# Small loads moved in a block's queue, and one weight piece's low half moved behind the last gated part

## What was changed

The router's weights and biases and the norm gains (five loads) are issued in the recurrence, the router's into constants no longer used. The first layer's vectors are issued behind the chunk in slot 9, into the room of the attention's output, and one 0.5 MB row of an expert's down weights directly behind them instead of behind chunk 6. Each layer turns its vectors at its own entry, where VectorE copies them straight from PSUM; before, they were turned one stage ahead and kept in a copy. The low half of mix piece 3 is taken behind the loop over the gated parts instead of inside it after the third part.

```diff
--- before.py
+++ after.py
@@ -299,7 +299,6 @@
     for j in range(4):
         use(("att", j), j)
         use(("rwkv", j), 4 + j)
-    use("rows", 2)
     for i in range(4):
         for h in range(2):
             use(("out", i, h), 2 * i + h)
@@ -1015,6 +1014,14 @@
     def rec_sync(sp):
         sp.wait_ge(dve_made, made("operands", 1))
         load_gate(sp, m, a, 2)
+        for q in (U_CUM, U_CUM + 1):
+            sp.wait_ge(filled[q % REC_BANKS], q // REC_BANKS + 1)
+        for name, c0, c1 in (("group", 0, 4), ("expert", 4, 4 + N_EXP)):
+            sp.dma_start(m.router_w[:, :, c0:c1], a[f"w_{name}_router"][0].rearrange("(c p) n -> p c n", p=P)
+                         ).then_inc(m.router_in, 16)
+            sp.dma_start(m.router_b[:, c0:c1], a[f"b_{name}_router"].to_broadcast([P, c1 - c0])
+                         ).then_inc(m.router_in, 16)
+        sp.dma_start(m.gain_rows[:, :], a["norm2_gain"][0].rearrange("(p c) -> p c", p=P)).then_inc(m.router_in, 16)
         for g in range(3, WHOLE + 2):
             sp.wait_ge(m.gate_done, 2 * (g - 2))
             load_gate(sp, m, a, g)
@@ -1659,25 +1666,20 @@
         sp.wait_ge(m.gate_lo, 4)
         load_mix_piece(sp, m, a, 2)
         load_expert_chunk(sp, m, a, 2)
-        load_rows(sp, m, a, 0)
-        sp.wait_ge(branch_lo_done, 2)
-        for name, c0, c1 in (("group", 0, 4), ("expert", 4, NL)):
-            sp.dma_start(m.router_w[:, :, c0:c1], a[f"w_{name}_router"][0].rearrange("(c p) n -> p c n", p=P)
-                         ).then_inc(m.router_in, 16)
-            sp.dma_start(m.router_b[:, c0:c1], a[f"b_{name}_router"].to_broadcast([P, c1 - c0])
-                         ).then_inc(m.router_in, 16)
-        sp.dma_start(m.gain_rows[:, :], a["norm2_gain"][0].rearrange("(p c) -> p c", p=P)).then_inc(m.router_in, 16)
+        def load_extra_row(f):
+
+            src = a["w_expert_down"][0, CHUNKS[EXTRA][1]].rearrange("(p c) n -> p c n", p=P)
+            sp.dma_start(m.extra_rows[f], src[:, f, :]).then_inc(m.first_rows[f], 16)
+
         for i in range(RING, MIX_PIECES):
             sp.wait_ge(split_lo, i - RING + 1)
             load_mix_piece(sp, m, a, i)
             if i == RING + 1:
                 sp.wait_ge(m.gate_done, 2 * GATES)
                 load_expert_chunk(sp, m, a, TOP)
-        def load_extra_row(f):
-
-            src = a["w_expert_down"][0, CHUNKS[EXTRA][1]].rearrange("(p c) n -> p c n", p=P)
-            sp.dma_start(m.extra_rows[f], src[:, f, :]).then_inc(m.first_rows[f], 16)
-
+                sp.wait_ge(branch_lo_done, 2)
+                load_rows(sp, m, a, 0)
+                load_extra_row(1)
         for g in (3, 4, APART, 5, 6, 7):
             if g == 3:
                 sp.wait_ge(gated, 4)
@@ -1690,7 +1692,7 @@
                     await_filled(sp, ("logits", t))
             load_expert_chunk(sp, m, a, g)
             if g == 6:
-                for f in (2, 3, 1):
+                for f in (2, 3):
                     load_extra_row(f)
 
     def mix_tensor(pe):
@@ -1728,11 +1730,6 @@
             if 4 + j >= REC_BANKS:
                 pe.wait_ge(m.gate_taken, 2 * GATES - 5 + j)
             branch("rwkv", j, 1 + j // 2, 2 * (j % 2) * P, 2)
-
-        pe.wait_ge(m.rows_in, ROWS_IN)
-        b = MIX_AT["rows"][0]
-        await_drained(pe, ("att", b))
-        turn_rows(pe, m, b).then_inc(filled[b], 1)
 
         def out_free(i, h):
             b, n = MIX_AT["out", i, h]
@@ -1829,10 +1826,6 @@
         act.preload_act_table_set("natural_log_exp_and_others")
         split(2)
         split(3)
-        await_filled(act, "rows")
-        act.activation(m.vec_next, m.ps[:, MIX_AT["rows"][0], 0:P], ACT.Copy)
-        act.activation(m.taps_next, m.ps[:, MIX_AT["rows"][0], P:P + 6 * FF].rearrange("p (k c) -> p k c", k=3), ACT.Copy
-                       ).then_inc(drained[MIX_AT["rows"][0]], 1)
         split(4)
         split(5)
         squares(0, 0, 2)
@@ -1876,8 +1869,7 @@
             dve.tensor_tensor(x, x, part[:, :, :], ALU.add)
             dve.drain()
             dve.tensor_tensor(lo, x, hi.bitcast(F32), ALU.subtract).then_inc(gated, 1)
-            if j == 2:
-                split_low(3)
+        split_low(3)
         split_low(4)
         dve.wait_ge(m.router_in, 16 * 5)
         dve.tensor_tensor(m.router_w, m.router_w, m.vec[:, VEC["norm2_gain"]:VEC["norm2_gain"] + KC].rearrange(
@@ -2544,16 +2536,17 @@
     turns = (0, 1, 2, 7)
     for n in range(4):
         use(("turn_mix", n), turns[n])
+    use(("vec", 0), 3)
     for j in range(2):
         use(("conf_a", j), 3 + j)
     n = 1
-    for name, count in (("conf_gate", 1), ("sb_q", 1), ("sb_k", 1), ("vec", 1), ("ret_q", 1),
+    for name, count in (("conf_gate", 1), ("sb_q", 1), ("sb_k", 1), ("ret_q", 1),
                         ("sb_score", 4), ("ret_k", 1), ("ret_v", 1), ("swap", 2), ("tail", 4), ("sb_v", 1),
                         ("ret_score", 4), ("sc_c", 1), ("sb_out", 2), ("sc_h", 1), ("ret_out", 2), ("sc_b", 1),
                         ("ret_mean", 1), ("ret_g", 1), ("ret_var", 1), ("conf_mean", 1), ("conf_var", 1)):
         for k in range(count):
             use((name, k), n % BANKS)
-            n += 1
+            n += 2 if name == "sb_k" else 1
     for n in range(4):
         use(("out", n), 3 + n)
     for n in range(4):
@@ -2609,24 +2602,24 @@
     for name in ("norm_mix_pre_2", "norm_ffn_pre_2", "conf_dw_b_2",
                  "conf_ln_g_2", "conf_ln_b_2", "ret_norm_g_2"):
         src = a[name][l:l + 1, :].rearrange("o (c p) -> (o c) p", p=P)
-        eng.dma_start(m.rows1[VEC2[name]:VEC2[name] + src.shape[0], :], src).then_inc(m.rows_in, 16)
+        eng.dma_start(m.rows1[l][VEC2[name]:VEC2[name] + src.shape[0], :], src).then_inc(m.rows_in, 16)
         n += 1
     for name in ("sc_conv_w_2", "conf_dw_w_2"):
         src = a[name][l].rearrange("k (c p) -> (k c) p", p=P)
-        eng.dma_start(m.rows1[VEC2[name]:VEC2[name] + src.shape[0], :], src).then_inc(m.rows_in, 16)
+        eng.dma_start(m.rows1[l][VEC2[name]:VEC2[name] + src.shape[0], :], src).then_inc(m.rows_in, 16)
         n += 1
     for k in range(3):
-        eng.dma_start(m.rows2[:, k, :], a["ffn_conv_w_2"][l, k, :].rearrange("(c p) -> c p", p=P)
+        eng.dma_start(m.rows2[l][:, k, :], a["ffn_conv_w_2"][l, k, :].rearrange("(c p) -> c p", p=P)
                       ).then_inc(m.rows_in, 16)
         n += 1
     assert 16 * n == ROWS_IN
 
 
-def turn_rows(pe, m, b):
-
-    pe.transpose(m.ps[:, b, 0:P], m.rows1, m.c("ident"))
+def turn_rows(pe, m, b, l):
+
+    pe.transpose(m.ps[:, b, 0:P], m.rows1[l], m.c("ident"))
     for k in range(3):
-        mm = pe.transpose(m.ps[:, b, P + 2 * FF * k:P + 2 * FF * (k + 1)], m.rows2[:, k, :],
+        mm = pe.transpose(m.ps[:, b, P + 2 * FF * k:P + 2 * FF * (k + 1)], m.rows2[l][:, k, :],
                           m.c("ident")[0:2 * FF, 0:2 * FF])
     return mm
 
@@ -2649,7 +2642,6 @@
     x_lo = sb_r("x_lo", [P, KC, SEQ])
     vec = sb("vec2", [P, P])
     ff_taps = sb("ff_taps", [P, 3, 2 * FF])
-    vec_next, taps_next = m.vec_next, m.taps_next
     gain = sb("post_gain", [P, D])
     padded = sb("conf_pad", [P, 2, SEQ + TAPS - 1])
     sc_pad = sb("sc_pad", [P, 2, SEQ + 2])
@@ -2772,6 +2764,7 @@
     def layers_sync(sp):
         sp.wait_ge(S["scaled"], 1)
         load_piece(sp, m, a, 0, RAW - 1)
+        await_filled(sp, 0, "vec")
         load_rows(sp, m, a, 1)
         for l in range(2):
             for i in range(RAW, PIECES):
@@ -2917,14 +2910,14 @@
                             mm.then_inc(filled[banks[2 * t + cs[0]]], 1)
                 return mm
 
+            pe.wait_ge(m.rows_in, (l + 1) * ROWS_IN)
+            b = free("vec")
+            turn_rows(pe, m, b, l).then_inc(filled[b], 1)
             turn("turn_mix", 0)
             project("conf_a")
             project("conf_gate")
             project("sb_q")
             project("sb_k")
-            pe.wait_ge(m.rows_in, 2 * ROWS_IN)
-            b = free("vec")
-            turn_rows(pe, m, b).then_inc(filled[b], 1)
             project("ret_q")
             for name in ("sb_q", "sb_k"):
                 await_drained(pe, l, name)
@@ -3236,8 +3229,10 @@
                     dve.drain()
 
             scales(0)
-            dve.tensor_copy(vec[:, :], vec_next[:, :])
-            dve.tensor_copy(ff_taps[:, :, :], taps_next[:, :, :])
+            b = await_filled(dve, l, "vec")
+            dve.tensor_copy(vec[:, :], m.ps[:, b, 0:P])
+            dve.tensor_copy(ff_taps[:, :, :], m.ps[:, b, P:P + 6 * FF].rearrange("p (k c) -> p k c", k=3)
+                            ).then_inc(drained[b], 1)
             dve.drain().then_inc(S["vec_set"], 1)
             split_low(0 if l == 0 else 1)
             for c in range(KC):
@@ -3264,10 +3259,6 @@
             split_low(4)
             conf_taps(5, 10)
             split_low(5)
-            b = await_filled(dve, l, "vec")
-            dve.tensor_copy(vec_next[:, :], m.ps[:, b, 0:P])
```

(17 more changed lines are left out.)

## What the kernel has to compute

```python
def hybrid_layer(x, ...):
    ...
    y_att = att.reshape(B, S, ATT_OUT_WIDTH).astype(x.dtype) @ w_att_out
    y_rwkv = rwkv7_time_mix(p_rwkv, ..., w_rwkv_out)
    gates = jax.nn.sigmoid(p_gate.astype(jnp.float32)).astype(x.dtype)
    mixed = gates[..., :D] * y_att + gates[..., D:] * y_rwkv
    x = x + mixed @ w_out
    x = x + hierarchical_moe(rms_norm(x, norm2_gain), w_group_router, b_group_router,
                             w_expert_router, b_expert_router, w_expert_gate, w_expert_up,
                             w_expert_down)
    return x

def hierarchical_moe(h, ...):   # 32 experts, width 512, two per token
    grp_prob = jax.nn.softmax((hf @ w_group_router).astype(jnp.float32) + b_group_router, axis=-1)
    ...
    hid = jax.nn.silu(xb @ w_expert_gate[e]) * (xb @ w_expert_up[e])
    return hid @ w_expert_down[e]

def second_block(x, ...):       # two layers
    for l in range(DEPTH_2):
        h = rms_norm_2(x, norm_mix_pre[l])
        proj = h @ w_in[l]
        ...
        mix = jnp.concatenate([y_conf, y_sb, y_ret, y_sc], axis=-1) @ w_out[l]
        x = x + rms_norm_2(mix, norm_mix_post[l])
        f = conv_ffn(rms_norm_2(x, norm_ffn_pre[l]), ffn_up[l], ffn_conv_w[l], ffn_down[l])
        x = x + rms_norm_2(f, norm_ffn_post[l])
    return x
```

## The kernel as it stood

| what | value |
|---|---|
| median of 3 runs | 1337.79 us (1336.04 to 1341.63) |
| the profiled execution | 1338.47 us, span 1336.7 us |
| TensorE matmul busy | 1141.0 us, 85% of the span |
| VectorE busy | 734.5 us, 55% |
| ScalarE busy | 487.2 us, 36% |
| moved by DMA | 349.52 MB, mean 261 GB/s |
| from 312 to 720 us: DMA engines' busy share, rate | 1.01, 426 GB/s |
| from 312 to 720 us: TensorE busy | 240.11 of 408 us |
| chain that ended last, by engine | PE 65%, DMA 17%, DVE 3% |

### One profiled run, no edit

One profiled execution on the slowest core, in us unless ns is written; L12 is line 12 of the kernel. 1 busy time (PEld: TensorE's weight loads), 2 busy tenths in 40 slices (PEclk: granted clock), 3 DMA queues, 4 the chain that ended last, 5 costly groups with the idle time before them and its releaser, 6 DMA issues.

```text
span 1336.7 us, 22765 instructions
## 1 busy us (share of the span) xinstructions
PE 1141.0 (85%) x9669; PEld 901.7 (67%) x9669; DVE 734.5 (55%) x1115; ACT 487.2 (36%) x657; POOL 2.7 (0%) x11
## 2 busy tenths in 40 slices
PE   7999989997647375565638999999999999999998
PEld 6998878983213131221213998899998998899997
DVE  6487755852101010110102999887777899777776
ACT  4543435330000000000002556644556556644444
POOL 0000000000000000000000000000000000000000
PEclk9999999998877687787779999999999999999999
DMA  8942225999999999999999735576656535576650
GB/s 271 284 153 65 65 78 208 339 421 423 427 427 427 428 426 426 429 427 426 427 424 380 250 122 165 179 214 190 189 160 203 158 125 163 172 214 193 190 158 32
DMA packets 180986, 349.52 MB, mean 261 GB/s; under 512 B 8140, under 2 KB 154737, under 8 KB 167954
## 3 DMA queue, kind: packets, MB, share of 16 engines
q1 hardware_dynamic: 180394, 347.40, 71.3%
q10 hardware_dynamic: 488, 0.62, 0.2%
HBM read 346.93 MB, written 3.43 MB: 262 GB/s over the span
## 4 chain that ended last, share of the span: by engine, by line
PE 65%; DMA 17%; DVE 3%; issue 2%; SPq 1%; ACT 1%; DVEq 1%; ACTq 0%
PE ps L2876 25%; PE ps L2912 11%; DMA expert_ring<-in_w_expert_up 7%; PE ps L2059 6%; DMA expert_top<-in_w_expert_up 4%; PE ps L2090 3%; DMA expert_early<-in_w_expert_up 2%; DMA expert_ring<-in_w_expert_gate 2%; PE ps L225 2%; PE ps L2047 2%; PE ps L2104 2%; PE ps L1708 2%; PE ps L2850 2%; PE ps L2888 2%; PE ps L254 1%
## 5 line engine op out<-in xcount | busy, mean ns | idle before, releaser
L2059 PE MATMUL ps<-expert_ring,w_slot 128*32 128x512 f32 x640 | 115.3, 717 | 95.5 <-DMA expert_ring<-in_w_expert_gate 42.7
L2132 DVE TENSOR_TENSOR hT<-ps,hT 128x512 f32<-128x512 f32 x8 | 8.5, 1067 | 341.8 <-PE ps L2059 341.8
L3224 DVE TENSOR_TENSOR w_lo<-expert_early,w_hi 128x2048 fp32r<-128x2048 f32 x80 | 182.8, 2291 | 24.1 <-ACT w_hi L3018 20.6
L3018 ACT ACTIVATE w_hi<-expert_early 128x2048 fp32r<-128x2048 f32 x80 | 153.1, 1920 | 52.6 <-PE ps L2912 30.9
L2059 PEld LDWEIGHTS ps<-expert_ring,w_slot 128*32 128x32 f32 x640 | 30.3, 129 | 159.7 <-issue 159.6
L2876 PE MATMUL ps<-x_hi,w_hi 128*128 128x256 f32 x960 | 131.6, 280 | 0.0
L2876 PE MATMUL ps<-x_hi,w_lo 128*128 128x256 f32 x960 | 129.2, 277 | 0.0
L2876 PE MATMUL ps<-x_lo,w_hi 128*128 128x256 f32 x960 | 129.2, 277 | 0.0
L2876 PEld LDWEIGHTS ps<-x_hi,w_hi 128*128 128x128 f32 x960 | 120.5, 188 | 3.7 <-issue 1.6
L2876 PEld LDWEIGHTS ps<-x_lo,w_hi 128*128 128x128 f32 x960 | 118.5, 188 | 0.0
L2876 PEld LDWEIGHTS ps<-x_hi,w_lo 128*128 128x128 f32 x960 | 118.5, 188 | 0.0
(11 more groups left out here) (531 smaller groups left out, 2073.8 us busy)
## 6 DMA issues: line engine op xcount, KB each, us to landing
expert_ring<-in_w_expert_gate SPq DMA_DIRECT2D x22, 2048.0 KB, 29.0
expert_ring<-in_w_expert_up SPq DMA_DIRECT2D x18, 2048.0 KB, 28.4
expert_early<-in_ffn_up SPq DMA_DIRECT2D x36, 1024.0 KB, 6.0
expert_ring<-in_w_expert_down SPq DMA_DIRECT2D x14, 2048.0 KB, 30.0
w_slot<-in_w_in SPq DMA_DIRECT2D x26, 1024.0 KB, 5.5
expert_early<-in_w_in SPq DMA_DIRECT2D x20, 1024.0 KB, 5.4
expert_early<-in_ffn_down SPq DMA_DIRECT2D x18, 1024.0 KB, 5.0
expert_early<-in_w_expert_gate SPq DMA_DIRECT2D x6, 2048.0 KB, 26.2
```

The costliest lines, as they stand in the source:

```text
L2059: mm = pe.matmul(m.ps[rows_of(e), b, :], x_quad[:, k, rows_of(e)], w[e][:, k, :], start=(k == 0), stop=(k == KC - 1))
L3018: act.activation(w_hi[:, half_slot(l, i), :], raw_slot(m, i), ACT.Copy).then_inc(S["w_hi"], 1)
L3224: dve.tensor_tensor(w_lo[:, s, :], raw_slot(m, i), w_hi[:, s, :].bitcast(F32), ALU.subtract).then_inc(S["w_lo"], 1)
```

## Expected

From about 312 to 720 us the kernel was taken as bound by one stream of expert weights at 426 GB/s. +2.5 us of slip less 1 us of stream room gave about +1.5 us: 1339.3 us, range 1335.5 to 1343.

## Timing with the edit

Run time stayed within half a per cent, up by 0.3%.

The changed kernel took 1342.26 us (median of 20 runs, 1339.64 to 1346.18); the kernel before, in 20 runs beside it, 1337.84 us (1335.13 to 1344.74). The ratio is 1.003, with a 95% interval of 1.002 to 1.004: the change costs about 4.4 us. The profiled execution has a span of 1341.0 us, against 1336.7.

The account below looks back on a forecast made before the run.

Parts of the forecast that it names:

- How it costs: Around 262 us: the low half ends at 262.2 instead of 259.4 us, and all 24 TensorE matmuls come after it.
- The size of the slip: Behind the low half of mix piece 3: output, router, first experts and the stream's refill slip by 2.5 us.
- Less 1 us of stream room: Weight stream from 237.66 us: removing small loads frees the queue, mostly lost again ahead of 262 us; some 1 us stays.
- The rival, the idle stretch of the stream ahead of 262 us: Ahead of the third expert chunk: 3.7 us idle and the slip both in full give 1344 us; slower 5%.
- the rival's 1340 us: Third expert chunk issued near 259.5 instead of 262 us: if the idle stretch is paid, 2.3 us less; no chance given.

## Review

### Why the prediction was right in its direction and too small in its size

**The main cause of the measured +4.4 us (1337.84 to 1342.26 us, ratio 1.003, 1.002 to 1.004) is the place of the low half of mix piece 3 in VectorE's order.** With the low half alone put back, and every moved load kept, the kernel took 1337.76 us beside 1337.47 us for the kernel before (ratio 1.0003, 0.9994 to 1.0012). With the low half alone moved, and no load touched, it took 1341.75 us beside the same 1337.47 us (1.0032, 1.0019 to 1.0044).

**How it costs: right.** The prediction said that VectorE has the same work in both orders, while TensorE has 24 matmuls left behind the low half where it had 4 left behind the last gated part, and that the first experts, and the refill of the weight stream with them, slip by that. The traces show just this: TensorE waits 3.44 us, then runs the 24. The dose agrees: with TensorE's order changed so that 16 follow the low half, the kernel took 1339.69 us beside 1337.47 us for the kernel before (1.0016, 1.0007 to 1.0025).

**The size of the slip: too small.** Forecast were 2.5 us. Measured are 3.8 us: the first refill of the stream, the load into the first slots that the experts free, is issued 172.23 us behind a mark ahead of the change (eight matmuls at the start of the recurrence), against 168.41 us before. The term that was mis-sized is TensorE's tail behind the last thing that VectorE hands it. The prediction let this tail grow by 2.63 us, the time that the 20 matmuls took before; it grew by 3.64 us, from 0.71 us for 4 matmuls to 4.35 us for 24. The missing part is the clock, which the prediction did not have: in the two profiled executions of near variants in which the granted clock stayed at 1.00, the same 24 took 3.00 and 3.01 us. So the order alone is worth 2.3 us of tail, and the clock, which fell right after the wait, 1.35 us. In finer windows of the changed kernel (stretch, length, busy us of PE, PEld, DVE, ACT, POOL, granted clock, DMA share, GB/s):

```profile
258.00:262.00 4.00, 0.56 (x5) 0.43 (x4) 3.57 (x4) 0.00 (x0) 0.00 (x0) 1.00 0.25 82
262.00:264.00 2.00, 2.00 (x15) 2.00 (x14) 2.00 (x2) 0.00 (x0) 0.00 (x0) 0.73 0.57 166
264.00:266.00 2.00, 2.00 (x12) 2.00 (x11) 0.09 (x1) 0.03 (x1) 0.00 (x0) 0.50 1.21 443
```

0.50 is the lower of the two levels, 1.2 GHz; 1.00 is 2.4 GHz. TensorE had done 0.56 us of work in the 4 us before the fall; the kernel before had done 3.68 us there and stayed at 1.00. The Trainium skill, "TensorE: Matmul & The Clock Gate", What's actually happening, describes these two states and says that idleness brings the lower one. The changed kernel's trace agrees with that rule, and so does the one with the low half alone moved (0.50 from 262 to 264 us behind a wait of 3.16 us). With the wait filled by matmuls of constants the clock stayed at 1.00. But it also stayed at 1.00 in one execution with an unfilled wait of 3.43 us, the one with the third expert chunk loaded earlier, where TensorE had done 0.60 us of work in those 4 us. So a wait of this length brings the lower clock in some executions and not in others, and that the filling prevents it is not shown. What the clock is worth in the kernel's time is not settled either: the kernel with the filled wait took 1340.69 us beside 1336.8 us (1.0028, 1.0018 to 1.0038), which is not told apart from the change itself.

The rest of the 3.8 us is small and of both signs: 0.56 us from slower gate and attention products ahead of the wait (15.36 against 14.80 us for the same 128 matmuls, a difference that the change does not explain, as other variants with the same code had 14.80 too), 0.26 us in VectorE's chain, and -0.63 us outside the stretch.

**"Less 1 us of stream room": wrong.** The prediction granted the queue changes 1 us. They did what was said of them (the small load 1.51 instead of 6.87 us of queue, the ninth chunk issued 5 us earlier from the mark, the hole of 194 GB/s filled to 343), but none of it reaches the end. A stream that has been emptied gains nothing from having been emptied sooner; it goes on when the experts free their slots. The prediction had said this itself, and then still booked the room as a gain. The four combinations show it (medians, and the profiled executions from the mark):

| kernel | median us | refill | layers' entry | refill to entry |
|---|---|---|---|---|
| before | 1337.84 (1337.47 beside the next two) | 168.41 | 607.23 | 438.8 |
| queue changes alone | 1337.76 | 167.35 | 607.87 | 440.5 |
| low half alone | 1341.75 | 171.74 | 611.42 | 439.7 |
| both (the change) | 1342.26 | 172.23 | 612.03 | 439.8 |

With the queue changes the layers are entered 0.6 us later with either place of the low half, and the medians show no difference (1.0003, 0.9994 to 1.0012). The microsecond that the change loses between refill and entry (439.8 against 438.8 us) is there without the queue changes too (439.7).

**The sum.** 3.8 us of slip and 1.0 us between refill and entry are the 4.8 us that the profiled pair shows at the layers' entry, and 4.3 us at the end of the span; the medians say 4.4. Forecast were 2.5 less 1, so 1.5 us. The range (1335.5 to 1343 us) held the time, with little room left at the top.

**The rival, the idle stretch of the stream ahead of 262 us: not the main cause.** With the low half alone moved, the stream ran at 414 GB/s from 254 to 260 us, and the loss was whole; with the queue changes alone it ran at 297 GB/s there, and there was none. Nor was the stream behind when the late loads began. These are the windows from 100 to 155 and from 155 to 183 us behind the mark (columns as above; the last is GB/s), in the kernel before and in the changed one:

```profile
229.09:284.09 55.00, 54.38 (x466) 53.44 (x465) 39.79 (x43) 19.95 (x20) 0.00 (x0) 1.00 0.97 369
284.09:312.09 28.00, 26.61 (x212) 13.79 (x212) 14.91 (x68) 7.37 (x15) 0.00 (x0) 1.00 1.01 416
```

```profile
228.12:283.12 55.00, 51.35 (x423) 50.84 (x423) 39.00 (x42) 18.52 (x17) 0.00 (x0) 0.97 0.96 370
283.12:311.12 28.00, 27.85 (x226) 16.42 (x228) 14.28 (x68) 7.55 (x15) 0.00 (x0) 1.00 0.90 340
```

Up to 155 us both had moved the same (369 and 370 GB/s over 55 us), in spite of the idle stretch. The loss comes in the next 28 us, in which the queue's loads wait for TensorE's output pieces and for the experts' slots: 340 instead of 416 GB/s is 2.1 MB, about 5 us of the stream at 426 GB/s, by estimate. With the queue changes alone the first window had 391 GB/s and the second 372: 1.2 MB ahead, and nothing of it left at 183 us. With the third expert chunk issued 2.8 us earlier the kernel took 1342.1 us beside 1337.47 us (1.0029, 1.0016 to 1.0042). This interval does not exclude the rival's 1340 us; but against the variant with the filled wait, whose clock also stayed at 1.00 and whose refill came at the same point (170.3 and 170.4 us), it was 0.6 MB ahead at 138 us and no longer at 183 us. A small share of the idle stretch in the time is not excluded: from refill to entry the seven profiled executions lie between 438.8 and 440.5 us, and no run says what orders them.

**The layers' entry, where the vectors are now turned and copied straight from PSUM, does not show:** from there to the end it is 600.9 us after, 600.4 before, and with these parts kept and only the low half put back the whole kernel was as fast as before.

### What to carry to other kernels

When two results of one engine are both wanted by a third, count what the third has left to do behind each of them, in its program order, and let the one with the longer tail come first: here the other order left 24 matmuls instead of 4 at the end, and cost 4.4 us of 1338. A freed queue or an earlier load is worth nothing where the stream runs dry again later at a point set by compute, so look for the next hole in the stream before booking room in it. And a wait in front of dense matmuls may cost more than its length, since the clock can fall after it: here that cost 1.35 us after a wait of 3.44 us, though not in every execution.

### What the runs showed of the hardware

- A wait of the same length did not always cost clock. After 3.44 us of waiting the granted clock fell to 0.50 in the changed kernel; after 3.43 us, with the third chunk moved ahead, it stayed at 1.00 in the profiled execution, and the 24 matmuls took 3.01 us instead of 4.35. With waits of only 1.09 and 1.17 us and six matmuls between them it fell to 0.50 too. The Trainium skill, "TensorE: Matmul & The Clock Gate", What's actually happening, says that the gate's watch runs free of the kernel, which would explain the difference; these runs do not show it directly.
- At a granted clock of 1.00 the same matmuls (128x256, the same operands) run at two paces: the 96 of the middle output pieces took 10.88 us with the low half put back and 11.31 us in the kernel before, 113 and 118 ns each. Which stretch is slow changes from one execution to the next: in one, a layer's groups of 96 ran at 11.31 us where others had 10.91, and the time from the layers' entry to the end was 603.5 us instead of 598.8 to 600.9. None of these runs explains it.
- The same small load of a bias row, repeated to 128 partitions, held SyncE's queue for 6.87 us some 4 us behind a 2 MB chunk, with the DMA engines full (430 GB/s), and for 1.51 us in the recurrence, where they moved 159 GB/s. That the full engines are the reason is likely, but no run separates it from the queue's own load.
